# Summing the squares of the second channel norm on VectorE before one product with ones

## The chip, the cores and the metric

The kernel runs on one core of one Trainium2 chip. TensorE (PE) multiplies matrices, VectorE (DVE) and ScalarE (ACT) work elementwise, GpSimd (POOL) here splits weights into two parts, and SyncE (SP) issues DMAs. The metric is the device time of one execution in microseconds. Three runs of the kernel before gave 3487.29, 3487.43 and 3490.28 us, a median of 3487.43 us.

## The reference, cut to what matters

Two layers of a diffusion trunk run over 128 context tokens and 1024 latent tokens with 1024 channels. The part that matters here is the second normalisation of each layer, between the mixers' output projection and the feed-forward part:

```python
def rms_norm(x, g):
    xf = x.astype(jnp.float32)
    y = xf * lax.rsqrt(jnp.mean(xf * xf, axis=-1, keepdims=True) + EPS)
    return (y * g.astype(jnp.float32)).astype(x.dtype)
...
    out = jnp.concatenate([mla_out, fnet_out, gqa_out], axis=-1) @ w_out
...
    x = x + gate1 * mix
    h = rms_norm(x, g2) * (1 + scale2) + shift2
    x = x + gate2 * ((jax.nn.silu(h @ w_gate) * (h @ w_up)) @ w_down)
```

The mean of the squares goes over the 1024 channels of each token.

## The kernel before

The activations `x` stay in the on-chip memory with channels on partitions: eight tiles of 128 channels, each of 1152 tokens. The tokens are worked on in three thirds of 384 (`G = 3`, `GW = 384`), so there are 24 tiles of 128 x 384 (`G * DK`).

Each product of the projections is made of three matmuls in a reduced 32-bit form (`mm3`: high by high, high by low, low by high), eight times over for the 1024 input channels, so an output tile takes 24 matmuls. `out_tile(n)` gives the order of the 24 output tiles: first channel tiles 0 to 3 of each third in turn (n from 0 to 11), then channel tiles 4 to 7, each for all three thirds.

For tile n of the output projection TensorE writes one of four banks (`ps[:, n % 4]`), after waiting for the gated add of tile n - 4. VectorE then adds the gated result to `x` (`add_gated`, L1823; two instructions in the first third, where context and latent tokens have different gates, else one), and ScalarE squares the new tile into one of four buffers (`wk[:, i % 4]`, L1067). TensorE sums the squares over the channels with a matmul whose other operand is all ones (`sum_square`, L1930), one product in plain 32-bit form for each of the 24 tiles. It accumulates over the eight channel tiles in one bank per third (`sum_bank`). The product for tile n - 4 stands in TensorE's queue behind tile n, so four products are left after the last tile and its own:

```python
                for n in range(G * DK + 4):
...
                    if n >= 4:

                        k, g = out_tile(n - 4)
                        sum_square(norm2, n - 4, g, k)
```

The same function serves the first norm of each layer, which the change leaves alone.

When the sums of a third are there, ScalarE takes the root (`root_x`, L1045 and L1046), VectorE refines it in three steps (`newton`, L1463 to L1468) and then makes the two parts of the normalised input (`norm_split`, L1479 and L1489) with ScalarE between them (L1080). The first feed-forward matmuls follow these tile by tile (`nx_done`). ScalarE runs its 24 squares first, then the first root; the roots of the next thirds come after the fifth tile of the third before.

Before the projection, VectorE and ScalarE scale and split the mixers' outputs (L1811, L1802, L1366) while TensorE spreads the reciprocals of the softmax sums (`rc_rows`, L2326). GpSimd splits the weights (L945 and L947, in the feed-forward loop L1015 and L1017). It waits for a ring slot to come free and, for the last two weight units of the feed-forward's first chunk, for the whole norm (`nx_done`). The buffers `rs` and `nt` hold the results of the norm's roots, and other stages use their memory between.

Of the kernel before, what the change touches and what calls it, by code (L numbers as in the profile page):

```python
# [9 lines left out]
ALU = mybir.AluOpType  # L10
# [4 lines left out]
D_MODEL, DEPTH, EPS = 1024, 2, 1e-6  # L15
# [4 lines left out]
DK = D_MODEL // P  # L20
G, GW = 3, T // 3
# [81 lines left out]
STATS = 2 * G + R_NORMED  # L103
# [90 lines left out]
OUT_FIRST = 4  # L194
# [4 lines left out]
def out_tile(n):  # L199

    return (n % OUT_FIRST, n // OUT_FIRST) if n < OUT_FIRST * G else divmod(n, G)
# [65 lines left out]
def build(nc, a, o):  # L267
    ctx = ExitStack()
    with ctx:
# [29 lines left out]
        wk = keep("wk", [P, 4, GW])  # L299
        kst_m = place("kst_m", [P, KEYS], F32, at[0] - 4 * GW * 4)  # L300
        rs_at = at[0]
        rs = keep("rs", [P, 3, GW])
        nt = keep("nt", [P, 3, GW])
        sums = place("sums", [P, 2, P], F32, rs_at + 4 * GW * 4)
        act_lo = place("act_lo", [P, 2, T], F32R, rs_at)
        ident = keep("ident", [P, P])
        ones = keep("ones", [P, P])
# [69 lines left out]
        ps = ctx.enter_context(nc.psum_tensor("ps", [P, 8, 512], F32))  # L377
# [18 lines left out]
        def sem(name):  # L396
            return ctx.enter_context(nc.semaphore(name))
# [5 lines left out]
        ev_mm, ev_done = sem("ev_mm"), sem("ev_done")  # L403
        ev_stored = [sem(f"ev_stored{i}") for i in range(EV_SLOTS)]
        lay_ready, sq_used = sem("lay_ready"), sem("sq_used")
        sq_done, stat_mm, stat_y0 = sem("sq_done"), sem("stat_mm"), sem("stat_y0")
        newt, stat_rs = sem("newt"), sem("stat_rs")
        nx_mul, nx_hi, nx_done = sem("nx_mul"), sem("nx_hi"), sem("nx_done")
        u_loaded, u_split = sem("u_loaded"), sem("u_split")
# [45 lines left out]
        ada_row_done, ada_tr = sem("ada_row_done"), sem("ada_tr")  # L455
        ada_mm, ada_ev = sem("ada_mm"), sem("ada_ev")
        g_fin_loaded, y_tr, y_sum, y_out_done = sem("g_fin_loaded"), sem("y_tr"), sem("y_sum"), sem("y_out_done")
        y_root, y_newt = sem("y_root"), sem("y_newt")
        y_stored = sem("y_stored")


# [46 lines left out]
        def sum_bank(n0, g):  # L508
            return (6, 7, 5)[g] if n0 == 2 * G * DK else 5 + g
# [30 lines left out]
        def settle(eng):  # L540


            eng.sem_inc(settled, 1)
# [479 lines left out]
        def _(act):  # L1023
# [25 lines left out]
            def norm_x(l, stat0, n0, which, out0=0):  # L1049

                if which == 1:

                    act.wait_ge(mix_split, out0 + G * DK)
                for i in range(G * DK):
                    if which == 1:

                        k, g = out_tile(i)
                        act.wait_ge(out_add, out0 + i + 1)
                    else:
                        g, k = divmod(i, DK)  # L1060
                        if l:
                            act.wait_ge(down_add, (l * CHUNKS - 1) * G * DK + 6 + i + 1)
                        else:
                            act.wait_ge(x_ev_dve, 3 * (g + 1))
                            act.wait_ge(x_ev_act, 3 * (g + 1))
                    act.wait_ge(sq_used, n0 + i + 1)
                    nc.scalar.activation(wk[:, i % 4, :], x[:, k, cols(g)], ACT.Square).then_inc(sq_done, 1)  # L1067

                def root_x(g):
                    act.wait_ge(sq_used, n0 + 4 + (G * DK - G + g + 1 if which == 1 else (g + 1) * DK))  # L1070
                    root(stat0 + g, sum_bank(n0, g), D_MODEL)

                root_x(0)
                if which == 0:
                    act.wait_ge(lay_ready, l + 1)
                for i in range(G * DK):
                    g, k = divmod(i, DK)
                    act.wait_ge(nx_mul, n0 + i + 1)
                    for c, c0, c1 in halves(g):
                        ins = nc.scalar.activation(h_hi[:, k, c0:c1], wk[:, i % 4, c0 - g * GW:c1 - g * GW],  # L1080
                                                   ACT.Identity, bias=lmod[:, 24 * which + k, c:c + 1])
                    ins.then_inc(nx_hi, 1)
                    if k == DK - 4 and g + 1 < G:
                        root_x(g + 1)

            for l in range(DEPTH):
# [147 lines left out]
                for e in range(E_QUP, EVJ):  # L1234
                    if e in ROPE_TILES:
                        j = ROPE_TILES.index(e)
                        n = P if j % 2 == 0 else 64
# [134 lines left out]
                with act.Fori(0, CHUNKS) as c:  # L1372
                    for j in range(6):
                        n = l * CHUNKS * 6 + c * 6 + j
                        g = j % 3
# [23 lines left out]
        def _(dve):  # L1399
# [102 lines left out]
            for l in range(DEPTH):  # L1502
# [318 lines left out]
                def add_gated(m, g, gate, bank, done):  # L1821
                    for c, c0, c1 in halves(g):
                        ins = nc.vector.scalar_tensor_tensor(  # L1823
                            out=x[:, m, c0:c1], in0=ps[:, bank, c0 - g * GW:c1 - g * GW],
                            scalar=lmod[:, gate + m, c:c + 1], in1=x[:, m, c0:c1], op0=ALU.mult, op1=ALU.add)
                    ins.then_inc(done, 1)

                for n in range(G * DK):
                    m, g = out_tile(n)
                    dve.wait_ge(out_mm, l * G * DK + n + 1)  # L1830
                    add_gated(m, g, 16, n % 4, out_add)
                    if n == 10:

                        dve.wait_ge(tr_mm, (l + 1) * 5)
                        nc.vector.tensor_copy(nat_out[:, :], ps[:, 4, 0:416]).then_inc(tr_ev, 1)
                norm_split(l * STATS + STATS - G, l * (2 * G * DK) + G * DK, 1)
                dve.wait_ge(nat_stored, (l + 1) * 48)
                nc.vector.memset(eps_t[:, 5:6], 0.0)
# [42 lines left out]
            for g in range(G):  # L1881
                tiles = slice(3 * g, 3 * g + 3)
                dve.wait_ge(y_root, g + 1)
                nc.vector.scalar_tensor_tensor(out=y_stat[:, 3, tiles], in0=y_stat[:, 2, tiles], scalar=-0.5,
                                               in1=y_stat[:, 2, tiles], op0=ALU.mult, op1=ALU.mult).then_inc(y_newt, 1)
                dve.wait_ge(y_newt, 3 * g + 1)
                nc.vector.tensor_tensor(y_stat[:, 3, tiles], y_stat[:, 3, tiles], y_stat[:, 1, tiles], ALU.mult)\
                    .then_inc(y_newt, 1)
                dve.wait_ge(y_newt, 3 * g + 2)
                nc.vector.scalar_tensor_tensor(out=y_stat[:, 4, tiles], in0=y_stat[:, 3, tiles], scalar=1.5,  # L1890
                                               in1=y_stat[:, 2, tiles], op0=ALU.add, op1=ALU.mult).then_inc(y_newt, 1)
                dve.wait_ge(y_newt, 3 * g + 3)
                for i in range(3 * g, 3 * g + 3):
                    nc.vector.scalar_tensor_tensor(out=y_out[:, i, :], in0=y_ps(i), scalar=y_stat[:, 4, i:i + 1],
                                                   in1=g_fin[:, :], op0=ALU.mult, op1=ALU.mult).then_inc(y_out_done, 1)
# [3 lines left out]
        def _(pe):  # L1899
# [23 lines left out]
            def sum_square(n0, i, g, k):  # L1923

                pe.wait_ge(sq_done, n0 + i + 1)
                if n0 == 2 * G * DK and i == DK:
                    pe.wait_ge(f_ev, CHUNKS)
                if n0 == 2 * G * DK and i == 2 * DK:
                    pe.wait_ge(down_add, CHUNKS * G * DK + 6)
                nc.tensor.matmul(ps[:, sum_bank(n0, g), 0:GW], ones[:, :], wk[:, i % 4, :], start=(k == 0),  # L1930
                                 stop=(k == DK - 1)).then_inc(sq_used, 1)

            def sum_squares(n0):
                for i in range(G * DK):
                    sum_square(n0, i, *divmod(i, DK))
# [33 lines left out]
            for l in range(DEPTH):  # L1969
# [4 lines left out]

                if l:
                    sum_squares(l * (2 * G * DK))

                def r_stat(r):
                    kind, t, g = R_JOBS[r]
# [353 lines left out]
                    rc_rows(q)  # L2333

                norm2 = l * (2 * G * DK) + G * DK
                for n in range(G * DK + 4):
                    if n < G * DK:
                        m, g = out_tile(n)
                        wh, wl = unit(U_OUT + m, P) if g == 0 else wtiles(U_OUT + m, P)
                        if m == 0:  # L2340
                            pe.wait_ge(mix_split, l * G * DK + (g + 1) * DK)
                        if n >= 4:
                            pe.wait_ge(out_add, l * G * DK + n - 3)
                        for k in range(DK):
                            ins = mm3(ps[:, n % 4, 0:GW], wh[:, k, :], wl[:, k, :], h_hi[:, k, cols(g)],
                                      h_lo[:, k, cols(g)], k == 0, k == DK - 1)
                        ins.then_inc(out_mm, 1)
                    for q in rc_after(n):
                        rc_rows(q)
                    if n >= 4:  # L2350

                        k, g = out_tile(n - 4)
                        sum_square(norm2, n - 4, g, k)
                    if n == 9:

                        pe.wait_ge(ctx_loaded, (l + 1) * 48)
                        settle(pe)
                        for i, (c0, w) in enumerate(((0, P), (P, P), (256, ROPE), (288, P))):
                            ins = nc.tensor.transpose(ps[:, 4, c0:c0 + w], ctx_in[0:w, i, :], ident[0:w, 0:w])
                        ins.then_inc(tr_mm, 1)  # L2360
# [132 lines left out]
```

## Time and profile before

| what | us |
|---|---|
| median of three runs | 3487.43 (3487.29 to 3490.28) |
| profiled execution | 3488.39 |
| its span | 3486.6 |
| busy PE, DVE, ACT, POOL | 3312.9, 1874.8, 761.4, 793.6 |
| mean granted clock of TensorE | 0.968 |

Rows of the timeline give the start, the duration, the engine, the line, the operation, what it writes and reads, and in brackets how long the engine had been idle and what ended that. Matmuls are pipelined: a row's duration overlaps the next one's, so what a matmul takes of the engine is seen from start to start. "PEld" rows are the loads of a matmul's fixed operand, which run ahead under the matmuls before them. A granted clock of 1.00 is 2.4 GHz, of 0.50 it is 1.2 GHz.

### The profile page before, as it was taken

The numbers are of one execution on the slowest core, as the hardware profiler recorded it, in microseconds if no ns is written. First come the engines' busy times: TensorE is split into PE (matmuls) and PEld (weight loads), VectorE is DVE, ScalarE is ACT, GpSimd is POOL, SyncE is SP. The second block draws the span as 40 slices with busy tenths as digits, with TensorE's granted clock in tenths as the row PEclk, the third lists the DMA queues.
The fourth block names the chain that finished last, engine by engine and source line by source line (L and its number), as shares of the span: only waits on it lengthen the run. The fifth ranks groups of instructions, "written<-read, shape, count | busy, mean of one in ns | idle before, by whom it ended". The sixth has DMA issues, their size and how long they took to land. (4 is left out here: it accounts for less than half of the span.)

```text
span 3486.6 us, 48826 instructions
## 1 busy us (share of the span) xinstructions
PE 3312.9 (95%) x17984; PEld 2911.8 (84%) x17984; DVE 1874.8 (54%) x3307; ACT 761.4 (22%) x1172; POOL 793.6 (23%) x430
## 2 busy tenths in 40 slices
PE   7898999989899999999998989999899999999998
PEld 5896655558899999999988966555698999999998
DVE  7536677762565555555564366778517333334334
ACT  4212444431300000000041124555312000000001
POOL 1311122132122222223113111223122323232320
PEclk9998999999999999999999989999899999999999
DMA  5433644322022212222214345221311111111101
GB/s 197 128 115 114 171 123 113 114 60 81 25 77 74 72 60 63 76 69 65 61 40 129 105 121 151 58 61 33 95 45 37 48 37 45 39 42 42 42 30 54
DMA packets 306216, 271.30 MB, mean 78 GB/s; under 512 B 65778, under 2 KB 268292, under 8 KB 306100
## 3 DMA queue, kind: packets, MB, share of 16 engines
q1 hardware_dynamic: 277248, 234.28, 23.1%
q10 hardware_dynamic: 28852, 35.49, 2.9%
q8 instruction: 72, 1.18, 0.1%
q14 instruction: 44, 0.36, 0.0%
HBM read 221.81 MB, written 48.02 MB: 77 GB/s over the span
## 5 line engine op out<-in xcount | busy, mean ns | idle before, releaser
L1902 PE MATMUL ps<-h_hi,w_hi 128*128 128x384 f32 (+1 forms) x3072 | 1065.5, 347 | 49.8 <-DVE h_lo L1489 30.9
L1903 PE MATMUL ps<-h_lo,w_hi 128*128 128x384 f32 (+1 forms) x3072 | 1042.8, 339 | 0.0
L1904 PE MATMUL ps<-h_hi,w_lo 128*128 128x384 f32 (+1 forms) x3072 | 1042.3, 339 | 0.0
L1902 PEld LDWEIGHTS ps<-h_hi,w_hi 128*128 128x128 f32 (+1 forms) x3072 | 582.7, 190 | 69.7 <-issue 31.9
L1903 PEld LDWEIGHTS ps<-h_lo,w_hi 128*128 128x128 f32 (+1 forms) x3072 | 582.5, 190 | 11.8 <-issue 1.6
L1904 PEld LDWEIGHTS ps<-h_hi,w_lo 128*128 128x128 f32 (+1 forms) x3072 | 581.6, 189 | 3.2
L1823 DVE SCALAR_TENSOR_TENSOR x<-ps,lmod,x 128x384 f32<-128x384 f32 (+2 forms) x768 | 369.6, 512 | 334.7 <-PE ps L1904 334.6
L1861 DVE TENSOR_TENSOR wk<-ps,wk 128x384 f32<-128x384 f32 x132 | 73.6, 557 | 669.4 <-PE ps L1904 665.1
L1379 ACT ACTIVATE wk<-ps 128x384 f32<-128x384 f32 x132 | 64.7, 492 | 1480.3 <-PE ps L1904 1461.5
L1015 POOL CAST w_hi<-w_stage 128x1024 fp32r<-128x1024 f32 x120 | 125.2, 1043 | 1055.0 <-PE ps L1904 877.3
L1902 PE MATMUL ps<-act_hi,w_hi 128*128 128x384 f32 x1056 | 358.8, 340 | 0.0
L1904 PE MATMUL ps<-act_hi,w_lo 128*128 128x384 f32 x1056 | 356.6, 338 | 0.0
L1903 PE MATMUL ps<-act_lo,w_hi 128*128 128x384 f32 x1056 | 355.3, 336 | 0.0
L1703 DVE TENSOR_REDUCE part_max<-ps 128x1 f32<-128x384 f32 x576 | 283.5, 551 | 91.1 <-PE ps L2148 90.7
L1017 POOL TENSOR_TENSOR w_lo<-w_stage,w_hi 128x1024 fp32r<-128x1024 f32 x120 | 288.5, 2404 | 9.6
L945 POOL CAST w_hi<-w_stage 128x1024 fp32r<-128x1024 f32 (+2 forms) x64 | 71.1, 1110 | 814.9 <-PE ps L1904 220.9
L1270 ACT ACTIVATE p_main<-ps 128x1024 f32<-128x1024 f32 x180 | 184.5, 1025 | 193.7 <-PE ps L1904 129.2
L1903 PEld LDWEIGHTS ps<-act_lo,w_hi 128*128 128x128 f32 x1056 | 199.1, 189 | 0.0
L1904 PEld LDWEIGHTS ps<-act_hi,w_lo 128*128 128x128 f32 x1056 | 198.8, 188 | 0.0
L1902 PEld LDWEIGHTS ps<-act_hi,w_hi 128*128 128x128 f32 x1056 | 198.5, 188 | 0.0
L947 POOL TENSOR_TENSOR w_lo<-w_stage,w_hi 128x1024 fp32r<-128x1024 f32 (+2 forms) x72 | 169.2, 2353 | 124.0 <-DVE w_hi L1543 118.9
L1722 DVE TENSOR_TENSOR p_acc<-p_acc,p_main 128x1024 f32<-128x1024 f32 x132 | 167.3, 1268 | 14.2 <-ACT p_main L1270 4.8
(285 smaller groups left out, 4103.8 us busy)
## 6 DMA issues: line engine op xcount, KB each, us to landing
w_stage<-in_w_ffn_gate SPq DMA_DIRECT2D x44, 512.0 KB, 3.7
w_stage<-in_w_ffn_up SPq DMA_DIRECT2D x44, 512.0 KB, 3.8
w_stage<-in_w_ffn_down SPq DMA_DIRECT2D x44, 512.0 KB, 3.2
f_buf<-in_w_ada SPq DMA_DIRECT2D x176, 128.0 KB, 2.1
ada_buf<-in_w_ada SPq DMA_DIRECT2D x36, 512.0 KB, 5.4
s_in<-ev_p ACTq DMA_DIRECT2D x66, 192.0 KB, 2.1
w_stage<-in_w_in SPq DMA_DIRECT2D x24, 512.0 KB, 3.8
ada_w<-in_w_ada SPq DMA_DIRECT2D x4, 2048.0 KB, 18.1
```

Of the source, the lines that this page charges most:

```text
L945: pool.tensor_copy(w_hi[:, s, 0:w], w_in_st[:, st, 0:w]).then_inc(unit_hi, 1)
L947: pool.tensor_tensor(w_lo[:, s, 0:w], w_in_st[:, st, 0:w], w_hi[:, s, 0:w].bitcast(F32), ALU.subtract).then_inc(unit_split, 1)
L1015: pool.tensor_copy(w_hi[:, s, :], w_in_st[:, st, :]).then_inc(unit_hi, 1)
L1017: pool.tensor_tensor(w_lo[:, s, :], w_in_st[:, st, :], w_hi[:, s, :].bitcast(F32), ALU.subtract).then_inc(unit_split, 1)
L1270: nc.scalar.activation(p_pair(half, i), s_pair(i), ACT.Exp).then_inc(exp_done, 1)
L1703: nc.vector.tensor_reduce(part_max[:, t, j:j + 1], ps[:, MAX_BANK + j, 0:MAX_W], AX_X, ALU.max)\
L1722: nc.vector.tensor_tensor(p_acc[:, half, :], one, p_pair(half, i), ALU.add).then_inc(sum_add, 1)
L1823: ins = nc.vector.scalar_tensor_tensor(out=x[:, m, c0:c1], in0=ps[:, bank, c0 - g * GW:c1 - g * GW], scalar=lmod[:, gate + m, c:c + 1], in ...
L1861: nc.vector.tensor_tensor(wk[:, 2 + j % 2, :], ps[:, 2 * g + 1, 0:GW], wk[:, j % 2, :], ALU.mult)\
L1902: nc.tensor.matmul(out, wh, xh, start=first, stop=False)
L1903: nc.tensor.matmul(out, wh, xl, start=False, stop=False)
L1904: return nc.tensor.matmul(out, wl, xh, start=False, stop=last)
```

## The change

In the second norm of both layers the squares are no longer summed over the channel tiles by TensorE. VectorE adds the squares of a third's tiles one after the other into `rs[:, g]` (`add_square`): the first add of a third takes the first two tiles, so a third has seven. The add for tile n - 1 stands in VectorE's queue behind the gated add of tile n. TensorE then makes one product with ones for each third (`square_sum`), placed behind tile 22, behind tile 23 and after that; it waits until the third's last add is done. ScalarE's root waits for these products through a new semaphore `sq_mm`; the adds now count in `sq_used`, which frees the buffers of squares. To keep the number of semaphores, the final norm's `y_newt` is gone and its steps count on in `newt`.

```diff
                 def root_x(g):
-                    act.wait_ge(sq_used, n0 + 4 + (G * DK - G + g + 1 if which == 1 else (g + 1) * DK))
+                    if which:
+                        act.wait_ge(sq_mm, G * l + g + 1)
+                    else:
+                        act.wait_ge(sq_used, n0 + 4 + (g + 1) * DK)
...
+                def add_square(i):
+
+                    k, g = out_tile(i)
+                    if k == 0:
+                        return
+                    n0 = l * (2 * G * DK) + G * DK
+                    dve.wait_ge(sq_done, n0 + i + 1)
+                    if k == 1:
+                        one = wk[:, (i - 1) % 4, :]
+                    else:
+                        dve.wait_ge(sq_used, n0 + 4 + (i if i < OUT_FIRST * G else i - G + 1))
+                        one = rs[:, g, :]
+                    nc.vector.tensor_tensor(rs[:, g, :], one, wk[:, i % 4, :], ALU.add)\
+                        .then_inc(sq_used, 2 if k == 1 else 1)
+
                 for n in range(G * DK):
                     m, g = out_tile(n)
                     dve.wait_ge(out_mm, l * G * DK + n + 1)
                     add_gated(m, g, 16, n % 4, out_add)
+                    if n >= 1:
+                        add_square(n - 1)
                     if n == 10:
 
                         dve.wait_ge(tr_mm, (l + 1) * 5)
                         nc.vector.tensor_copy(nat_out[:, :], ps[:, 4, 0:416]).then_inc(tr_ev, 1)
+                add_square(G * DK - 1)
                 norm_split(l * STATS + STATS - G, l * (2 * G * DK) + G * DK, 1)
...
+                def square_sum(n0, g, used, sums):
+
+                    pe.wait_ge(sq_used, n0 + 4 + used)
+                    settle(pe)
+                    nc.tensor.matmul(ps[:, sum_bank(n0, g), 0:GW], ones[:, :], sums[:, g, :], start=True, stop=True)\
+                        .then_inc(sq_mm, 1)
...
-                for n in range(G * DK + 4):
+                for n in range(G * DK + 1):
...
-                    if n >= 4:
-
-                        k, g = out_tile(n - 4)
-                        sum_square(norm2, n - 4, g, k)
+                    if G * DK - 2 <= n < G * DK + 1:
+                        square_sum(norm2, n - G * DK + 2, n, rs)
```

## Rows read from the trace of the kernel before

**Rows 1.** The page's first part: busy time, share of the span, instructions.

```profile
PE 3312.9 (95%) x17984; PEld 2911.8 (84%) x17984; DVE 1874.8 (54%) x3307; ACT 761.4 (22%) x1172; POOL 793.6 (23%) x430
```

**Rows 2.** Table by stretches: the projection at half and at full clock, both layers.

```profile
core 0: us, PE busy (x) PEld busy (x) DVE busy (x) ACT busy (x) POOL busy (x), PEclk, DMA share, GB/s
...
806.25:812.35 6.10, 6.07 (x19) 6.10 (x20) 1.83 (x6) 2.06 (x4) 0.00 (x0) 0.50 0.01 3
812.35:905.31 92.96, 92.96 (x505) 87.64 (x504) 12.73 (x24) 9.97 (x19) 20.45 (x12) 1.00 0.14 43
...
2522.40:2616.92 94.52, 94.52 (x514) 89.20 (x513) 12.73 (x24) 9.97 (x19) 20.45 (x12) 1.00 0.14 42
```

**Rows 3.** The products with ones, by source line: count, duration ns min/median/max.

```profile
L1930 PE MATMUL ps<-wk,ones x192: 483/486/590, 22.1 to 2619.8; 128*128 128x384 f32 x192
```

**Rows 4.** Timeline of the first layer, from the product behind tile 21 on.

```profile
895.53 0.36 PEld L1930 LDWEIGHTS ps<-wk,ones 128*128 128x128 f32 x2
...
896.86 0.34 PE L1902 MATMUL ps<-h_hi,w_hi 128*128 128x384 f32 x1
...
900.33 0.34 PE L1904 MATMUL ps<-h_hi,w_lo 128*128 128x384 f32 x1
900.33 0.36 PEld L1930 LDWEIGHTS ps<-wk,ones 128*128 128x128 f32 x2
900.50 0.81 PE L1930 MATMUL ps<-wk,ones 128*128 128x384 f32 x2
900.71 0.62 DVE L1823 SCALAR_TENSOR_TENSOR x<-ps,lmod,x 128x384 f32<-128x384 f32 x1 [4.06 <-PE ps L1904]
...
905.14 2.94 PEld L1930 LDWEIGHTS ps<-wk,ones 128*128 128x128 f32 x10
```

**Rows 5.** Timeline of the first layer, behind the last tile.

```profile
905.31 3.39 PE L1930 MATMUL ps<-wk,ones 128*128 128x384 f32 x10
905.51 0.62 DVE L1823 SCALAR_TENSOR_TENSOR x<-ps,lmod,x 128x384 f32<-128x384 f32 x1 [4.19 <-PE ps L1904]
906.22 0.52 ACT L1067 ACTIVATE wk<-x 128x384 f32<-128x384 f32 x1 [4.28 <-DVE x L1823]
907.45 0.49 ACT L1045 ACTIVATE nt<-ps 128x384 f32<-128x384 f32 x1 [0.71 <-PE ps L1930]
...
909.93 0.56 DVE L1463 SCALAR_TENSOR_TENSOR nt<-nt 128x384 f32<-128x384 f32 x1 [3.80 <-ACT nt L1046]
...
913.32 0.75 DVE L1489 SCALAR_TENSOR_TENSOR h_lo<-wk,lmod,h_hi 128x128 fp32r<-128x128 f32 x2 [0.21 <-ACT h_hi L1080]
...
914.33 0.66 PE L1902 MATMUL ps<-h_hi,w_hi 128*128 128x384 f32 x1 [5.63 <-DVE h_lo L1489]
```

**Rows 6.** Timeline of the second layer, ScalarE's first root.

```profile
2619.06 0.49 ACT L1045 ACTIVATE nt<-ps 128x384 f32<-128x384 f32 x1 [0.71 <-PE ps L1930]
```

**Rows 7.** VectorE tensor_tensor of two on-chip tiles: its source line; one beside GpSimd.

```profile
L1866 DVE TENSOR_TENSOR act_lo<-wk,act_hi x132: 557/559/2652, 947.3 to 3434.5; 128x384 fp32r<-128x384 f32 x132
...
1034.88 2.40 POOL L1017 TENSOR_TENSOR w_lo<-w_stage,w_hi 128x1024 fp32r<-128x1024 f32 x1
...
1035.04 2.65 DVE L1866 TENSOR_TENSOR act_lo<-wk,act_hi 128x384 fp32r<-128x384 f32 x1
```

**Rows 8.** Timeline: a VectorE result that TensorE waits for.

```profile
781.34 0.56 DVE L1811 TENSOR_TENSOR wk<-wk,ps 128x384 f32<-128x384 f32 x1 [3.46 <-PE ps L2326]
...
781.95 0.63 PEld L2326 LDWEIGHTS ps<-sums,ident 108*64 108x64 f32 x12 [0.31 <-DVE wk L1811]
```

**Rows 9.** GpSimd's timeline of the first layer, its next work after the stretch.

```profile
943.57 1.04 POOL L945 CAST w_hi<-w_stage 128x1024 fp32r<-128x1024 f32 x1 [63.26 <-DVE h_lo L1489]
```

**Rows 10.** Table by stretches around waits of TensorE, and the longest half-clock stretch.

```profile
923.30:925.00 1.70, 0.42 (x4) 0.09 (x2) 1.66 (x5) 0.62 (x1) 0.00 (x0) 1.00 0.00 0
925.00:928.40 3.40, 3.40 (x19) 3.23 (x20) 3.40 (x7) 1.85 (x3) 0.00 (x0) 1.00 0.00 0
...
802.90:806.20 3.30, 0.00 (x0) 0.00 (x0) 3.11 (x11) 1.05 (x2) 0.00 (x0) 0.90 0.54 141
...
269.70:293.40 23.70, 18.66 (x77) 16.67 (x76) 8.97 (x14) 4.80 (x8) 4.09 (x4) 0.50 0.53 139
```

More of the change, by code:

```diff
@@ L405, in build @@
         lay_ready, sq_used = sem("lay_ready"), sem("sq_used")
-        sq_done, stat_mm, stat_y0 = sem("sq_done"), sem("stat_mm"), sem("stat_y0")
+        sq_done, sq_mm, stat_mm, stat_y0 = sem("sq_done"), sem("sq_mm"), sem("stat_mm"), sem("stat_y0")
         newt, stat_rs = sem("newt"), sem("stat_rs")
@@ L457, in build @@
         g_fin_loaded, y_tr, y_sum, y_out_done = sem("g_fin_loaded"), sem("y_tr"), sem("y_sum"), sem("y_out_done")
-        y_root, y_newt = sem("y_root"), sem("y_newt")
+        y_root = sem("y_root")
         y_stored = sem("y_stored")
@@ L1884, in _ @@
                 nc.vector.scalar_tensor_tensor(out=y_stat[:, 3, tiles], in0=y_stat[:, 2, tiles], scalar=-0.5,
-                                               in1=y_stat[:, 2, tiles], op0=ALU.mult, op1=ALU.mult).then_inc(y_newt, 1)
-                dve.wait_ge(y_newt, 3 * g + 1)
+                                               in1=y_stat[:, 2, tiles], op0=ALU.mult, op1=ALU.mult).then_inc(newt, 1)
+                dve.wait_ge(newt, 2 * DEPTH * STATS + 3 * g + 1)
                 nc.vector.tensor_tensor(y_stat[:, 3, tiles], y_stat[:, 3, tiles], y_stat[:, 1, tiles], ALU.mult)\
-                    .then_inc(y_newt, 1)
-                dve.wait_ge(y_newt, 3 * g + 2)
+                    .then_inc(newt, 1)
+                dve.wait_ge(newt, 2 * DEPTH * STATS + 3 * g + 2)
                 nc.vector.scalar_tensor_tensor(out=y_stat[:, 4, tiles], in0=y_stat[:, 3, tiles], scalar=1.5,
-                                               in1=y_stat[:, 2, tiles], op0=ALU.add, op1=ALU.mult).then_inc(y_newt, 1)
-                dve.wait_ge(y_newt, 3 * g + 3)
+                                               in1=y_stat[:, 2, tiles], op0=ALU.add, op1=ALU.mult).then_inc(newt, 1)
+                dve.wait_ge(newt, 2 * DEPTH * STATS + 3 * g + 3)
                 for i in range(3 * g, 3 * g + 3):
```

## The prediction

> **What bounds the kernel now.** I read the page's first part to see which engine is busy, then the table by stretches for the output projection and what follows it, then the source line of the products that the change touches, then the timeline around the last tiles, and last the rows that bound what VectorE and the clock may do.
>
> TensorE's matmul records cover 95% of the span [rows 1]. In the stretch from the moment the clock is full (812.35 us) to the last projection matmul (905.31 us) TensorE is busy for the whole 92.96 us at a granted clock of 1.00, while VectorE works 12.73 us, ScalarE 9.97 us and GpSimd 20.45 us; the same stretch of the second layer is 94.52 us of 94.52 [rows 2]. So here anything taken out of TensorE's stream shortens the kernel, and VectorE has four fifths of its time free. What comes next is different: from 905.31 to the first matmul of the feed-forward part (914.33) TensorE waits for a chain of ScalarE and VectorE [rows 5].
>
> **What the removed work costs.** The products of squares with ones have 192 matmul records, so each of the 96 products is two passes [rows 3]; half of them (24 in each layer) belong to the second norm. Their recorded 0.486 us is overlapped, so I price them by spacing. The products behind tiles 21, 22 and 23 start to load their weights at 895.53, 900.33 and 905.14: one tile with one product takes 4.805 us. Within a tile, from 896.86 to 900.33, twenty matmuls take 3.47 us, so one takes 0.1735 us and a tile of 24 takes 4.16 us [rows 4]. A product costs 4.805 - 4.16 = 0.645 us. The ten passes at the end give the same: (3.39 - 0.486) / 9 = 0.323 us a pass, twice that is 0.645 [rows 3, 5].
>
> Of the 24 products of a layer, 19 (those after tiles 4 to 22, counting from 0) stand in the stream between tile 4 and the end of tile 23; all 19 run at full clock. The other five stand behind the last tile. Taking the 19 out frees 19 x 0.645 = 12.26 us of stream in a layer.
>
> **What the change puts back on TensorE.** After tile 22 stands the product of the first third, and it waits for a sum that cannot be ready. The add of tile 21 stands on VectorE behind the gated add of tile 22, which waits for tile 22's own last matmul. So TensorE, having issued tile 22, waits for: the gated add to start (900.71, where the next pass could have started at 900.50: 0.21 us) [rows 4]; the gated add, 0.62 us, and the add of squares. The trace has no such add of this tile pair; its nearest rows are 128 x 384 float32 tensor_tensor instructions with both inputs in SBUF, median 0.559 us [rows 7]. Then the hand-over: a VectorE result at 781.34 + 0.56 = 781.90 let a TensorE weight load begin at 781.95, 0.05 us [rows 8]; at the feed-forward start it took 0.26 us until the first matmul, the weight load included (913.32 + 0.75 = 914.07 to 914.33) [rows 5]. Lower bound, if each VectorE instruction overlaps the next by 0.09 us and half of a weight load (0.1 us) is exposed: 0.21 + 0.53 + 0.47 + 0.05 + 0.1 = 1.36 us; upper bound 0.21 + 0.62 + 0.56 + 0.26 = 1.65 us. I take 1.55, nearer the upper end, since neither VectorE instruction was seen to overlap behind a wait. The product itself is 0.645. Net in the stream: -12.26 + 1.55 + 0.645 = -10.07 us a layer (-10.25 to -9.97).
>
> The second such wait, for tile 22's add, comes after the last tile, where nothing but the third product is queued behind it on TensorE; TensorE is idle there until the feed-forward anyway (5.63 us) [rows 5]. It costs nothing as long as the sums of thirds two and three are ready before their roots, which ScalarE takes after the fifth of the eight tiles of the preceding third.
>
> **What changes behind the last tile.** Before: ScalarE's last square ends at 906.74, then it idles 0.71 us for the third of the five queued products and starts the first root at 907.45; the second layer shows 0.71 again [rows 5, 6]. After: the first third's product is done before tile 23, so the root follows the square at once: -0.7 us, bounded by 0 (something else comes last) and 0.78 (overlapped issue). VectorE's last two adds run under ScalarE's square and its root, and end about 2.1 us after the last matmul, where the Newton step starts 4.62 us after it (909.93 - 905.31), 3.9 after the change [rows 5]. From there the chain is the same to the first feed-forward matmul, and everything later hangs on it or on TensorE.
>
> **The adds on VectorE.** 24 - 3 = 21 adds a layer (one for each tile but the first of each third) of 0.56 us are 11.8 us, in a stretch in which VectorE is idle for 80 of 93 us; per tile it needs 0.74 + 0.56 = 1.3 of 4.16 us. TensorE may run four tiles ahead of the gated adds, so a late one has slack. The moved waits (squares, sums) are met long before. The renamed semaphore in the final norm counts the same steps: nothing.
>
> A GpSimd instruction can hold such an add back: beside a 2.40 us GpSimd subtraction (from 1034.88) a tensor_tensor took 2.65 us instead of 0.56 [rows 7]. GpSimd's next work after the stretch starts at 943.57 and had idled 63.26 us before it, until the norm was through, so its last work in the stretch ended at 880.3 [rows 9]. Its release is the end of tile 17, five tiles ahead of the wait, and both move together, so the adds of tiles 21 to 23 do not meet it. The Trainium skill (SBUF — State Buffer, Who interferes with whom) says that a VectorE instruction with two SBUF inputs and a GpSimd instruction that reads SBUF exclude each other for a whole instruction; the trace agrees (2.65 us), and by that rule alone, were GpSimd busy at the wait, the sum would be 2.1 us a layer worse.
>
> **The sum.** (-10.07 - 0.7) x 2 layers = -21.5 us. The profiled execution took 3488.39 us (its span is 3486.6), which gives 3466.9; it is 0.96 us above the median of the runs, 3487.43, so for a median I say 3466.0 us, 0.6% faster. With the bounds, from the median: -(10.25 + 0.78) x 2 = -22.1 (3465.4) and -9.97 x 2 = -19.9 (3467.5). The runs themselves lie 3 us apart (3487.29 to 3490.28), so the likeliest case's own range is 3463 to 3469. A difference under 0.2%, 7 us, could hardly be told from none.
>
> **Rivals.**
> - *The clock falls at the new wait.* Idle stretches do lower it: after 3.3 us without a matmul the next 6.1 us ran at 0.50 [rows 2, 10]. But between 923.30 and 925.00 TensorE worked 0.42 of 1.70 us, and the 3.4 us behind it ran at 1.00 [rows 10]; the new wait is of that size. If it fell, tile 23 would run at the 0.321 us a matmul of the half-clock stretch (6.10 / 19) [rows 2]: 24 x (0.321 - 0.1735) = 3.5 us a layer, 3473.
> - *GpSimd holds the add at the wait*: 2.65 - 0.56 = 2.1 us a layer, 3470.2. Against it stands the idle GpSimd of [rows 9].
> - *The wait is shorter or the tail gains more*, because the adds run ahead in a way I do not see: without the 1.55 us, 3462.9.
> - *The gain is given back later.* If the feed-forward start hung on weights, on GpSimd or on a DMA, up to all 21.5 us would come back, 3487.4. But its wait is put down to VectorE's norm (5.63 us), and GpSimd's next work waits for that norm too [rows 5, 9].
> - *Slower:* the wait starts a long half-clock stretch in which TensorE sets the time. Half clock costs half its length, so it would have to last 21.5 us longer in each layer to eat the gain, and 28.5 us to show as slower by over 0.2%. The longest such stretch in the trace covers 23.7 us and belongs to another stage with far fewer matmuls (77 of them) [rows 10]; at that length the time would be 3466.0 + 2 x 23.7 / 2 = 3489.7, no measurable change. A stretch of 32 us in each layer would give 3498.
>
> **How the numbers follow.** The sum as it stands 0.74; the clock falls 0.08; GpSimd holds the add 0.06; more gain 0.06; given back later 0.04; slower 0.02. All but the last two are faster by over 0.2%; of "given back" half ends within 0.2%, as may one long clock stretch: faster 0.95, same 0.03, slower 0.02. The range reaches from the case of more gain to between the two dearer ones: 3461 to 3472, and leaves out part of the clock case and the last two.
>
> **What the profile after would show.** Right: 96 + 12 product passes in all; tiles 5 to 22 at 4.16 us spacing; one TensorE wait of about 1.55 us on VectorE's add before tile 23 in each layer; ScalarE's first root directly behind its last square; the full-clock stretch some 10 us shorter. Wrong: a clock of 0.50 on tile 23; adds of 2.6 us late in the stretch; a first feed-forward matmul that waits for something other than the norm; tiles still near 4.8 us.

## The result and the profile after

The changed kernel takes 3460.15 us (median of four runs, 3457.33 to 3465.32) against 3488.03 us for the kernel before, run beside it: a ratio of 0.9921, 95% interval 0.9909 to 0.9934. That is 27.9 us, where 21.5 were forecast, and 0.85 us below the stated range. The profiled execution took 3465.32 us, 23.1 us less than that of before (3488.39). The single runs of the changed kernel lie 8 us apart; those of before that the prediction saw lay 3 us apart.

The page's first part, of the changed kernel:

```profile
PE 3286.1 (95%) x17900; PEld 2892.7 (84%) x17900; DVE 1904.7 (55%) x3349; ACT 761.2 (22%) x1172; POOL 796.2 (23%) x430
```

TensorE has 84 records less than in [rows 1], as it must (42 products of two passes less), and VectorE 42 more. The table by stretches, the full-clock part of the projection in both layers:

```profile
core 0: us, PE busy (x) PEld busy (x) DVE busy (x) ACT busy (x) POOL busy (x), PEclk, DMA share, GB/s
...
813.90:897.23 83.33, 82.06 (x469) 81.11 (x468) 26.69 (x41) 9.98 (x19) 21.77 (x12) 1.00 0.16 47
...
2510.40:2594.80 84.40, 83.13 (x478) 82.20 (x476) 26.69 (x41) 9.99 (x19) 21.77 (x12) 1.00 0.16 47
```

In [rows 2] these were 92.96 and 94.52 us, so they are 9.6 and 10.1 us shorter now, with 36 matmul records less in each. VectorE has gone from 12.73 to 26.69 us and is still idle for two thirds. The source lines of the new product and the new add (count, ns min/median/max):

```profile
L2003 PE MATMUL ps<-rs,ones x12: 486/504/561, 892.3 to 2597.3; 128*128 128x384 f32 x12
```

```profile
L1843 DVE TENSOR_TENSOR rs<-rs,wk x36: 546/548/2656, 810.3 to 2596.2; 128x384 f32<-128x384 f32 x36
L1843 DVE TENSOR_TENSOR rs<-wk x6: 548/548/560, 809.2 to 2539.3; 128x384 f32<-128x384 f32 x6
```

An add takes 0.548 us. Five of the 21 of each layer took longer, 1.04 to 2.66 us, all of them beside GpSimd's weight work and the last of them at 870.86 us in the first layer, well ahead of the new wait; 2.66 is the size that [rows 7] showed. TensorE's timeline of the first layer around the new wait (the three matmul lines of `mm3` are L1923 to L1925 now):

```profile
890.74 0.34 PE L1925 MATMUL ps<-h_hi,w_lo 128*128 128x384 f32 x1
892.35 0.88 PE L2003 MATMUL ps<-rs,ones 128*128 128x384 f32 x2 [1.27 <-DVE rs L1843]
892.77 0.63 PE L1923 MATMUL ps<-h_hi,w_hi 128*128 128x384 f32 x1
893.24 0.34 PE L1924 MATMUL ps<-h_lo,w_hi 128*128 128x384 f32 x1
```

Between 890.74 and 893.24, 2.50 us, stand two matmuls of 0.1735 us, so the wait with its product costs 2.15 us; the prediction had 1.55 + 0.645 = 2.20. The clock stays at 1.00, as the table shows. All engines behind the last tile:

```profile
897.06 0.34 PE L1925 MATMUL ps<-h_hi,w_lo 128*128 128x384 f32 x1
897.43 0.62 DVE L1826 SCALAR_TENSOR_TENSOR x<-ps,lmod,x 128x384 f32<-128x384 f32 x1 [5.23 <-PE ps L1925]
897.97 1.23 DVE L1843 TENSOR_TENSOR rs<-rs,wk 128x384 f32<-128x384 f32 x2
898.08 0.52 ACT L1067 ACTIVATE wk<-x 128x384 f32<-128x384 f32 x1 [5.79 <-DVE x L1826]
898.51 0.47 ACT L1045 ACTIVATE nt<-ps 128x384 f32<-128x384 f32 x1
...
900.98 0.56 DVE L1466 SCALAR_TENSOR_TENSOR nt<-nt 128x384 f32<-128x384 f32 x1 [1.78 <-ACT nt L1046]
...
905.38 0.66 PE L1923 MATMUL ps<-h_hi,w_hi 128*128 128x384 f32 x1 [5.15 <-DVE h_lo L1492]
```

The root's first instruction follows the last square without idle time, where [rows 5] showed 0.71 us; from the last tile's last matmul to the first feed-forward matmul it is 905.38 - 897.06 = 8.32 us, before 914.33 - 905.14 = 9.19.

The measure I use from here is the **changed stretch**, from the first matmul of tile 4 to the first of the feed-forward part. Before: 806.28 to 914.33 = 108.05 us and, in the second layer, 2519.22 to 2625.94 = 106.72. After: 808.05 to 905.38 = 97.33 and 95.61 (from 2507.36). Together 21.8 us less. The forecast for just this was 21.5. So the stretch did what was forecast, and some 6 us of the medians' difference came from elsewhere. The two profiles, which lie only 23.1 us apart, show one such place: from the second feed-forward chunk of the first layer to tile 4 of the second layer it took 1510.75 us before (1008.47 to 2519.22) and 1507.66 after (999.70 to 2507.36), 3.1 us less, while tile 4 of the first layer began 1.8 us later.

### The profile page after: what moved, and what is told of

Read it like the earlier page. It is cut to its first block and busy times, and to the rows that moved or that the text cites. A ratio compares the mean times of both kernels' runs of the same rounds, so it can differ in the third digit from the quotient of the medians.

```text
span 3463.5 us, 48748 instructions
## 1 busy us (share of the span) xinstructions
PE 3286.1 (95%) x17900; PEld 2892.7 (84%) x17900; DVE 1904.7 (55%) x3349; ACT 761.2 (22%) x1172; POOL 796.2 (23%) x430
## 5 line engine op out<-in xcount | busy, mean ns | idle before, releaser
L1923 PE MATMUL ps<-h_hi,w_hi 128*128 128x384 f32 (+1 forms) x3072 | 1055.0, 343 | 49.9 <-DVE h_lo L1492 30.4
L1925 PE MATMUL ps<-h_hi,w_lo 128*128 128x384 f32 (+1 forms) x3072 | 1041.9, 339 | 0.0
L1923 PEld LDWEIGHTS ps<-h_hi,w_hi 128*128 128x128 f32 (+1 forms) x3072 | 582.2, 190 | 65.4 <-issue 31.0
L1925 PEld LDWEIGHTS ps<-h_hi,w_lo 128*128 128x128 f32 (+1 forms) x3072 | 581.2, 189 | 3.2
L1923 PE MATMUL ps<-act_hi,w_hi 128*128 128x384 f32 x1056 | 358.8, 340 | 0.0
L1925 PE MATMUL ps<-act_hi,w_lo 128*128 128x384 f32 x1056 | 356.6, 338 | 0.0
L1925 PEld LDWEIGHTS ps<-act_hi,w_lo 128*128 128x128 f32 x1056 | 198.9, 188 | 0.0
L1923 PEld LDWEIGHTS ps<-act_hi,w_hi 128*128 128x128 f32 x1056 | 198.5, 188 | 0.0
```

What stands on the lines that cost most here:

```text
L1923: nc.tensor.matmul(out, wh, xh, start=first, stop=False)
L1925: return nc.tensor.matmul(out, wl, xh, start=False, stop=last)
```

## Experiments

All ratios are to the kernel before, run on the same chip beside each. The experiments ran on three chips, on which its median was 3488.13 (e1 to e4), 3488.43 (e5 to e8) and 3488.30 us (e9 to e12). Every experiment was profiled once, so a profile shows one execution of the several that make a median.

**e1. The changed kernel again.** No edit.

> The changed kernel once more, unchanged. Theory A (the terms of the prediction are right and single executions scatter by some microseconds): the gain over the kernel before lies between 20 and 25 us, with executions spread over 5 to 8 us, and the profile shows 10 to 11 us between the start of tile 4 and the first feed-forward matmul in each layer. Theory B (the change gains about 5 us more somewhere that the prediction did not count): the gain is 27 to 29 us again, and a fast execution's profile shows a third stretch that became shorter.

3459.48 us, ratio 0.9923 (0.9910 to 0.9937): 28.7 us under before, so theory A's 20 to 25 missed. Its five runs were 3458.17, 3458.38, 3459.48, 3463.51 and 3465.91. The profiled one (3458.38) has a changed stretch of 96.93 and 96.14 us, no better than the first profile's in sum. What is shorter is the first feed-forward chunk of the first layer, from its first matmul to the first of the next chunk. The table by stretches for that chunk, of the kernel before:

```profile
914.33:1008.47 94.14, 85.13 (x449) 82.76 (x450) 74.50 (x148) 21.56 (x40) 24.50 (x14) 0.93 0.18 56
```

Of the first profile of the changed kernel:

```profile
905.38:999.70 94.32, 85.13 (x448) 82.73 (x449) 74.55 (x148) 21.56 (x40) 24.59 (x14) 0.92 0.18 56
```

And of e1, the same code:

```profile
904.50:993.33 88.83, 80.88 (x449) 78.14 (x449) 73.39 (x148) 21.56 (x40) 24.63 (x14) 0.97 0.20 60
```

The chunk takes 5.5 us less at a mean granted clock of 0.97 instead of 0.92: TensorE is busy 4.25 us less for the same matmuls, and idle 1.24 us less. Both can be seen at two waits of TensorE for VectorE. The kernel before had them, with half clock behind each, as its table by stretches shows:

```profile
958.10:961.20 3.10, 0.25 (x2) 0.00 (x0) 3.03 (x7) 0.00 (x0) 0.00 (x0) 1.00 0.34 102
962.60:965.90 3.30, 3.30 (x12) 3.30 (x12) 3.16 (x8) 0.49 (x1) 0.00 (x0) 0.50 0.28 81
979.50:983.00 3.50, 0.83 (x7) 0.58 (x6) 3.43 (x6) 0.00 (x0) 1.21 (x1) 1.00 0.22 60
983.10:989.80 6.70, 6.70 (x26) 6.70 (x26) 4.19 (x13) 0.00 (x0) 0.00 (x0) 0.50 0.14 42
```

In the first profile of the changed kernel, TensorE's timeline at both:

```profile
952.52 0.44 PE L1923 MATMUL ps<-h_hi,w_hi 128*128 128x384 f32 x1 [3.10 <-DVE wk L1882]
...
973.70 1.50 PE L1964 MATMUL ps<-ones,f_acc 128*128 128x2 f32 x9 [2.67 <-DVE f_acc L1872]
```

and the table by stretches at and behind each:

```profile
949.30:952.40 3.10, 0.11 (x1) 0.00 (x0) 3.03 (x7) 0.00 (x0) 0.00 (x0) 1.00 0.32 98
953.90:957.20 3.30, 3.30 (x12) 3.30 (x11) 3.16 (x8) 0.49 (x1) 0.00 (x0) 0.50 0.27 82
970.90:974.20 3.30, 0.63 (x6) 0.53 (x5) 3.23 (x6) 0.00 (x0) 1.07 (x1) 1.00 0.25 69
974.40:981.10 6.70, 6.70 (x25) 6.70 (x26) 4.24 (x14) 0.00 (x0) 0.00 (x0) 0.50 0.12 35
```

In e1 the timeline shows the same first wait, and a second one half as long:

```profile
951.65 0.44 PE L1923 MATMUL ps<-h_hi,w_hi 128*128 128x384 f32 x1 [3.10 <-DVE wk L1882]
...
969.99 1.92 PE L1964 MATMUL ps<-ones,f_acc 128*128 128x2 f32 x16 [1.40 <-DVE f_acc L1872]
```

and its table by stretches:

```profile
948.30:951.40 3.10, 0.24 (x2) 0.00 (x0) 2.99 (x8) 0.00 (x0) 0.00 (x0) 1.00 0.32 91
951.70:956.70 5.00, 5.00 (x29) 5.00 (x30) 4.83 (x12) 0.97 (x2) 0.00 (x0) 1.00 0.36 106
968.30:970.00 1.70, 0.30 (x3) 0.04 (x1) 1.67 (x5) 0.00 (x0) 0.48 (x1) 1.00 1.09 391
970.00:976.50 6.50, 6.29 (x40) 5.97 (x41) 6.43 (x13) 0.00 (x0) 3.13 (x2) 1.00 0.47 155
```

The same 3.10 us wait is followed by half clock in one execution and by full clock in another. So theory B's numbers came true, a gain of 27 to 29 us and a third stretch that became shorter, but not its reason: the same code does not always save this time. Nor is the chunk all. e1's profiled execution is 30.0 us under that of before: 21.7 us in the changed stretch, 5.3 in the first chunk and 4.2 between the second chunk and tile 4 of the second layer (1506.55 us), less 1.3 us that were lost ahead of tile 4 of the first layer.

**e2. The products behind the last tile.**

```diff
-                    if G * DK - 2 <= n < G * DK + 1:
-                        square_sum(norm2, n - G * DK + 2, n, rs)
+                    if n == G * DK:
+                        for gs_ in range(G):
+                            square_sum(norm2, gs_, G * DK - 2 + gs_, rs)
```

> All three products stand behind the last tile, so TensorE never waits for an add before tile 23. Theory A: the wait (1.5 us) and the product (0.65 us) leave the stream in both layers, 4.3 us less than the changed kernel as it is run beside it, and the first root still follows the last square. Rival (the wait before tile 23 is covered by something later): within 1 us of the changed kernel. Second rival (the first root now waits for the products): 1 to 2 us come back in each layer, so only 0 to 2 us less.

3460.55 us, 0.9917 (0.9903 to 0.9930), no less than e1's median. Its changed stretch is 94.77 and 93.48 us, 4.7 us shorter than in the first profile of the changed kernel, as theory A has it, and the tail stays at 8.32 us, so the second rival falls. But its profile has the long first chunk again, 94.28 us. The wait and its product did cost about 4.7 us in the two layers, a little over twice 2.15; the whole time hides it.

**e3 and e4. The change in one layer alone.**

```diff
-                    if k == 0:
+                    if k == 0 or l != 0:
...
-                    if G * DK - 2 <= n < G * DK + 1:
-                        square_sum(norm2, n - G * DK + 2, n, rs)
+                    if l == 0:
+                        if G * DK - 2 <= n < G * DK + 1:
+                            square_sum(norm2, n - G * DK + 2, n, rs)
+                    elif n >= 4:
+                        k, g = out_tile(n - 4)
+                        sum_square(norm2, n - 4, g, k)
```

The root's wait and the loop's length follow the same condition; e4 has 1 in place of 0.

> The change in the first layer alone; the second layer sums with 24 products as before. Theory A: 10.5 to 11 us under the kernel before. Theory B with the extra gain behind the first layer's feed-forward part: 14 to 17 us.

> The change in the second layer alone; the first layer sums with 24 products as before. Theory A: 10.5 to 11.5 us under the kernel before. Theory B with the extra gain in or behind the second layer: 14 to 17 us.

e3: 3471.61 us, 0.9958 (0.9945 to 0.9972), 16.5 us under before, with a first chunk of 88.85 us. e4: 3476.16 us, 0.9965 (0.9951 to 0.9978), 12.0 us, with a first chunk of 92.58 us. The second layer alone gives 1.9 us more than its stretch (before 106.72, e4 96.66 us), the first layer alone 5.3 (before 108.05, e3 96.82 us). The extra time thus points to the change in the first layer, where e1 showed it. But the two intervals overlap, and e3's profiled execution was the fastest of its five (3468.10 to 3480.95), so the medians alone do not prove it.

**e5 to e7. The wait in the first chunk shortened.** VectorE waits there for four loads of the next layer's modulation weights, issued only after other weights. These kernels issue them earlier (`load_next_ada` now takes the tiles to load); e5 is the kernel before, e6 the changed one, e7 is e2, each with this edit:

```diff
                 if l == 0:
+                    load_next_ada(0, first=True, tiles=range(F_RING))
                     for j in range(6):
                         load_ffn(0, j)
                     for j in range(3):
                         load_ffn(1, j)
-                    load_next_ada(0, first=True)
+                    load_next_ada(0, tiles=range(F_RING, F_TILES))
```

> The kernel before, with the first four loads of the next layer's modulation weights (128 KB each) issued ahead of the feed-forward weights, so that VectorE does not wait for them in the first feed-forward chunk of the first layer. The change itself is not in it. Theory A (the extra gain comes from half-clock stretches that follow TensorE's wait in that chunk in some executions and not in others): the wait of 6.6 us on VectorE and those of 3 us on TensorE go, the chunk shows no half clock in either kernel, and this kernel is 5 to 10 us faster than the kernel before. Theory B (the change itself makes that chunk shorter): this kernel is at most 5 us faster and the chunk keeps its length.

> The changed kernel with the same early loads. Theory A: 20 to 24 us under the kernel before with early loads, since with the wait gone only the forecast part of the gain (21.5 us) is left, plus or minus what other stages scatter. Theory B: 27 to 29 us under it.

> The changed kernel with all three products behind the last tile and the early loads. Theory A: 4 to 5 us under the changed kernel with early loads, now visible in the whole time as it was in the stretch, and the fastest of all. Rival (the late products give nothing over the whole kernel): within 1 us of it.

e5: 3484.21 us, 0.9989 (0.9980 to 0.9998), 4.2 us under before. Theory A had 5 to 10 us there, theory B at most 5. The 6.6 us wait on VectorE is gone, and TensorE's two waits have shrunk from 2.9 and 2.7 to 1.9 and 1.4 us; I had expected them to go, and the half clock with them, and one such stretch is still in the profiles of e5 and e6 (chunks of 90.2 and 88.6 us). e6: 3461.09 us, 0.9924 (0.9910 to 0.9937), 23.1 us under e5, inside theory A's 20 to 24; theory B's 27 to 29 missed. In the profiles the changed stretch gives 21.8 us of it and the chunk 1.6. So with the wait shortened in both, nearly only the forecast part of the gain is left. e6 is no faster than e1 (3459.48), as if most executions of e1 had escaped the half clock already; the one that was profiled had. e7: 3454.71 us, 0.9908 (0.9894 to 0.9922), 6.4 us under e6, all five runs under all of e6's, and the fastest of all; its changed stretch is 188.3 us in both layers together against 194.2 in e6.

**e8. The adds alone.** VectorE adds, but TensorE keeps its 24 products and the roots use these; the adds count in `sq_mm`, for which ScalarE's squares wait too.

```diff
-                    if G * DK - 2 <= n < G * DK + 1:
-                        square_sum(norm2, n - G * DK + 2, n, rs)
+                    if n >= 4:
+                        k, g = out_tile(n - 4)
+                        sum_square(norm2, n - 4, g, k)
```

> The 21 adds a layer on VectorE are made, but their sums are not used: all 24 products stay as in the kernel before. Theory A (the adds lie under TensorE's work): the stretch from tile 4 to the first feed-forward matmul keeps its 106.5 to 108 us and the time is that of the kernel before within 3 us. Rival (the adds cost TensorE something, by GpSimd or by late gated adds): 2 us or more in each layer, 3492 us or more.

3488.12 us, 0.9999 (0.9990 to 1.0008). The changed stretch is 108.09 and 106.65 us, that of before to 0.1 us. The adds cost nothing, GpSimd's hold included: here, too, five of the 21 adds of a layer took 1.04 to 2.24 us beside GpSimd.

**e9 to e12. A small delay before the chunk.** Idle products on VectorE ahead of the first Newton step of the first layer: two, four and five in the kernel before, one in the changed kernel (there into `rs[:, 0]`).

```diff
+                if stat == STATS - G:
+                    for spare in (rs[:, 0, :], rs[:, 1, :], rs[:, 2, :], wk[:, 1, :], wk[:, 2, :])[:2]:
+                        nc.vector.tensor_tensor(spare, nt[:, 1, :], nt[:, 0, :], ALU.mult)
```

> The kernel before with two idle products on VectorE (results unused, some 0.5 us each) ahead of the first Newton step of the second norm in the first layer: about 1.0 us of pure delay. Theory A2 (whether half clock follows TensorE's wait in the first feed-forward chunk depends on the moment at which this wait falls): the half-clock stretches stay, chunk 94 us, the time is that of the kernel before plus about 1 us. Rival C (the change shortens that chunk by itself, whatever the moment): plus 1 us as well.

> The same with four idle products, about 2.0 us of delay. Theory A2: with the wait some 2 us later part of the executions escape the half clock, the median falls by 0 to 3 us under that of the kernel before although work was added, and a profile without half clock there shows a chunk of 89 us. Rival C: plus 2 us, chunk 94 us.

> The same with five idle products, about 2.5 us of delay. Theory A2: most executions escape, 2 to 3 us under the kernel before. Rival C: plus 2.5 us, chunk 94 us.

> The changed kernel with one idle product, about 0.5 us of delay. Theory A2: the wait moves back towards where the kernel before has it, the half clock returns in most executions, and the median rises to 3463 to 3466 us, 3 to 6 us for half a microsecond of work, which leaves the 22 to 25 us that were forecast. Rival C: 3460 to 3461 us.

e12 is the clearest result of the study: 3466.67 us, 0.9935 (0.9922 to 0.9949), all five runs between 3464.67 and 3466.94; of the nine runs of the changed kernel itself seven are faster than all of these. Its tail is 8.78 us instead of 8.32, so the delay is 0.46 us; its median lies 7.2 us over that of e1, 0.7 us over theory A2's range. Rival C's 3460 to 3461 us is refuted here. The table by stretches shows the chunk long again:

```profile
904.59:999.00 94.41, 85.09 (x448) 82.66 (x449) 74.54 (x148) 21.57 (x40) 24.55 (x14) 0.92 0.18 56
```

Of the gain 21.6 us are left, where the forecast less the delay would be 21.0. That they come so close is partly chance: in the profile the changed stretch gives 20.5 us, and 2.6 come from between the second chunk and tile 4 of the second layer. On the kernel before the delays were 0.9, 1.9 and 2.3 us by the tail: 3487.57 us (0.9997, 0.9988 to 1.0007), 3488.68 (1.0003, 0.9994 to 1.0012) and 3490.16 (1.0003, 0.9994 to 1.0012). No median fell clearly under that of before (3488.30), so theory A2's numbers for e10 and e11 missed. The profiles of e9 and e10 have chunks of 94.0 and 94.3 us, as rival C has it, though e9 did not rise by 1 us nor e10 by 2. That of e11 has 91.5 us, and its eleven runs fall into two groups, five from 3485.52 to 3486.91 and six from 3490.16 up. But seven of the 27 runs of before lie under 3487 us as well, so it is not shown that a delay frees more executions of that kernel.

## Why the prediction was wrong

**What held.** The price of a product, 0.645 us, and the count of 19: the full-clock stretches are shorter by 9.6 and 10.1 us where 10.07 was forecast (9.97 at least). The new wait, 2.15 us with its product where 2.20 was forecast, and e2 gives it back (4.7 us in two layers). The root directly behind the last square: 0.87 us where 0.7 was taken, a little over the bound of 0.78, since the last square also starts 0.06 us sooner behind the last matmul. (The prediction counts from 905.31 and calls this the last projection matmul; that one began at 905.14, which changes no term.) The adds under TensorE's work: 0.0 us in e8. The second wait, behind the last tile, cost nothing. Summed, the changed stretch: 21.8 us (first profile) and 21.7 (e1) against 21.5. That these two agree so well is partly luck: over all profiles a layer that keeps its 24 products took 106.5 to 108.1 us (eleven stretches without an added delay, 107.4 on average), and one with the change 95.6 to 97.3 (nine, 96.7 on average), since half clock lasts longer or shorter at its start (2.9 us in the shortest of the eleven, 6.2 in the longest). The averages make it 21.3 us for two layers.

**The step that failed** is the sentence "From there the chain is the same to the first feed-forward matmul, and everything later hangs on it or on TensorE": I moved all that follows by the same amount, at unchanged length. What follows does not keep its length. The first feed-forward chunk has two waits of TensorE in the first layer (2.8 to 3.1 and 1.2 to 2.9 us in the profiles without the early loads). In the first profile 3.30 and 6.70 us of half clock stand behind them, in e1 none, and the chunks differ by 5.5 us. In the profiles in which the first layer is as before, and loads and tail untouched (before, e4, e8), the chunk was 94.1, 92.6 and 94.5 us; in those with the first layer changed (after, e1, e2, e3) 94.3, 88.8, 94.3 and 88.9.

The second place lies in the second layer, between the second chunk and tile 4. TensorE waits there for a square of ScalarE, and ScalarE for a load (14.46 us in the kernel before, 13.10 in the first profile of the changed one). TensorE's timeline of the kernel before:

```profile
1892.05 1.65 PE L1985 MATMUL ps<-wk,head_ones 128*128 128x384 f32 x2 [3.55 <-ACT wk L1152]
```

and of the first profile of the changed kernel:

```profile
1882.10 1.53 PE L2013 MATMUL ps<-wk,head_ones 128*128 128x384 f32 x2 [2.19 <-ACT wk L1155]
```

In all seven profiles whose first layer is as before this wait takes 2.7 to 3.6 us, in all seven with the first layer changed 2.1 to 2.5. From the second chunk to tile 4 of the second layer the former take 1507.4 to 1512.0 us, the latter 1506.5 to 1508.2; the four above 1510 (before, e4, e9, e10) are those in which the wait is longest (3.49 to 3.55 us). The prediction had no term for either place.

The range, too, rested on three runs 3 us apart; 27 later runs of the kernel before span 3484.32 to 3493.45 us. The waits of the first chunk and their half clock stood in the trace of the kernel before, and the range took no account of them.

**What was shown and what was not.** That the gain over the forecast hangs on the moment at which the later stages run is shown by e12: with 0.46 us of delay the gain is 7.0 us smaller than in e1, each against the kernel before on its own chip. That half clock behind the waits of the first chunk comes and goes is shown by two profiles of the same code, and with shorter waits in both kernels (e5, e6) 23.1 us of the difference are left. How the 6 us over the forecast divide in the medians between the chunk and the later place is not shown, since one execution of each kernel was profiled; in e1's they are 5.3 and 4.2 us, in the first profile -0.2 and 3.1.

The moment that counts for the chunk can be read from the granted clock. The chunk begins at half clock, behind the wait for the norm. In the eleven profiles without the early loads this half clock ends 2.8 to 4.1 us after the chunk's first matmul in the seven whose chunk took 94 us (3.8 in before, 4.1 in the first profile of the changed kernel and in e12), 4.3 and 4.5 us after it in the two with 89 us (e3, e1), and 4.9 and 5.5 us in those with 91.5 and 92.6 us (e11, e4). So the chunk's length follows the moment at which it begins against the changes of the clock, whichever kernel it is. This is an order that the profiles show; no experiment set that moment. Why the load in the second layer is waited for less in the changed kernel stays open.

**The rivals.** The clock at the new wait did not fall (1.00), GpSimd did not hold an add where it mattered, nothing was given back later, no long half-clock stretch came. "More gain" had 0.06 and the time nearest to the measured one (3462.9), but this is luck: the wait that it would have removed is there in full, and of its other reason, a tail that gains more, 0.17 us a layer came true.

## What to carry to other kernels

Price a matmul that stands in a busy stream by the spacing of its neighbours, not by its recorded duration, and look for the wait that its replacement puts in TensorE's queue: here 2.15 us a layer came back, and moving the products behind the last tile, with the early loads, took the kernel to 3454.7 us. When a stage before a known stall becomes shorter, the stall falls at another moment, and the half clock behind it may come or go; allow for that in the range. To see what a change does by itself, compare the stretch between two fixed instructions in the profiles before and after, beside the whole time, and in more than one of each: a layer that was not changed took 106.5 to 108.1 us here.

## What the runs showed of the hardware that I had not expected

The same TensorE wait of 3.10 us was followed by 3.3 us at 0.50 in one execution and by 5.0 us at 1.00 in another of the same code. With a delay of 0.46 us on VectorE the median was 7.2 us higher (3466.67 against 3459.48). VectorE adds that took up to 2.24 us beside GpSimd instead of 0.55 left the stretch of e8 as long as before (108.09 against 108.05 us), since TensorE did not have to wait for them.
